# Four score buffers and another order of maxima and divisions in the short query tiles of an attention stage

### What is the reference?

```python
for s0 in range(0, S, Q_BLOCK):          # Q_BLOCK = 128
    e = s0 + Q_BLOCK
    s = jnp.einsum("bqhd,bkhd->bhqk", q[:, s0:e], k[:, :e]) * scale
    mask = jnp.arange(e)[None, :] <= (s0 + jnp.arange(Q_BLOCK))[:, None]
    p = jax.nn.softmax(jnp.where(mask, s, -jnp.inf), axis=-1)
    outs.append(jnp.einsum("bhqk,bkhd->bqhd", p, v[:, :e]))
```

### Which lines change?

Three things change, all for units of tiles 0 to 3 (`short`). The four PSUM banks of the scores are used as four buffers of one bank in place of two of two banks, and unit `n` takes bank `n % 4`. The plain scores of `n` then wait for the exponential of `n - 4`; the first units of tile 4 take two banks and wait for both of their last readers. And VectorE makes the maxima of `n` and `n + 1` before the divisions of `n - 2` and `n - 1`. The lists of TensorE and ScalarE keep their order, tiles 4 to 7 all of theirs.

```diff
--- before.py
+++ after.py
@@ -4003,6 +4003,7 @@
 
     groups = [(n, range(c, min(c + 4, units[n][0] + 1))) for n in range(len(units)) for c in range(0, units[n][0] + 1, 4)]
     first_group = [next(g for g, (m, _) in enumerate(groups) if m == n) for n in range(len(units))] + [len(groups)]
+    short = lambda n: units[n][0] < BANK // P
     copies = lambda g, which: len([x for x in range(g) if x % 2 == which])
     sem = lambda n: core.sem(f"{name}_{n}")
     s_done, masked, e_done = sem("scores_done"), sem("masked"), sem("exp_done")
@@ -4020,6 +4021,8 @@
         ls = sb("ls", [P, HELD, 2])
         bar = sb("bar", [P, P])
         ps = ctx.enter_context(nc.psum_tensor(f"{name}_ps", [P, 2, 2 * BANK], F32))
+        banks = ps[:].rearrange("p a (b n) -> p (a b) n", n=BANK)
+        scores = lambda n: banks[:, n % 4] if short(n) else ps[:, n % 2]
         ps_t = ctx.enter_context(nc.psum_tensor(f"{name}_ps_t", [P, 2, BANK], F32))
         ps_o = ctx.enter_context(nc.psum_tensor(f"{name}_ps_o", [P, H, MLA_V], F32))
         with nc.Block(no_gpsimd_drain=True) as block:
@@ -4032,10 +4035,15 @@
 
                 def plain_scores(n):
                     qt, h = units[n]
-                    if n >= 2:
+                    if short(n):
+                        if n >= 4:
+                            pe.wait_ge(e_done, n - 3)
+                    elif short(n - 2):
+                        pe.wait_ge(e_done, n - 2 if n % 2 == 0 else n - 1)
+                    else:
                         pe.wait_ge(e_done, n - 1)
                     for k in key_blocks(n):
-                        nc.tensor.matmul(ps[:, n % 2, k], qnT[:, h, qt * P:(qt + 1) * P], knT[:, h, k], start=True, stop=False)
+                        nc.tensor.matmul(scores(n)[:, k], qnT[:, h, qt * P:(qt + 1) * P], knT[:, h, k], start=True, stop=False)
 
                 def turned_scores(n):
                     qt, h = units[n]
@@ -4043,7 +4051,7 @@
                     for k in key_blocks(n):
                         for m in range(2):
                             r = slice(64 * m, 64 * m + 64)
-                            last = nc.tensor.matmul(ps[:, m, k], qrT[r, h // 2, qt * P:(qt + 1) * P], krT[r, h // 2, k],
+                            last = nc.tensor.matmul(scores(n + m)[:, k], qrT[r, h // 2, qt * P:(qt + 1) * P], krT[r, h // 2, k],
                                                     start=False, stop=True)
                             if k == last_block:
                                 last.then_inc(s_done, 1)
@@ -4105,7 +4113,7 @@
                     if n >= HELD:
                         act.wait_ge(turned, first_group[n - HELD + 1])
                         act.wait_ge(scaled, n - HELD + 1)
-                    nc.scalar.activation(p[:, b, 0:(qt + 1) * P], ps[:, n % 2, 0:(qt + 1) * P], ACT.Exp,
+                    nc.scalar.activation(p[:, b, 0:(qt + 1) * P], scores(n)[:, 0:(qt + 1) * P], ACT.Exp,
                                          bias=st[:, b, 1:2], scale=rq[:, qt, h:h + 1], accum_out=ls[:, b, 0:1]) \
                         .then_inc(e_done, 1)
 
@@ -4141,22 +4149,26 @@
                     qt, h = units[n]
                     b = n % HELD
                     dve.wait_ge(s_done, n + 1)
-                    diag = ps[:, n % 2, qt * P:(qt + 1) * P]
+                    diag = scores(n)[:, qt * P:(qt + 1) * P]
                     ch.link(V.tensor_tensor(diag, diag, bar[:], ALU.add))
-                    ch.link(V.reduce_max(st[:, b, 0:1], ps[:, n % 2, 0:(qt + 1) * P], AX_X))
+                    ch.link(V.reduce_max(st[:, b, 0:1], scores(n)[:, 0:(qt + 1) * P], AX_X))
                     V.scalar_tensor_tensor(st[:, b, 1:2], st[:, b, 0:1], -1.0, rq[:, qt, h:h + 1], ALU.mult, ALU.mult).then_inc(nb_ready, 1)
 
                 for n in range(0, len(units) + LAG + 2, 2):
                     if n > LAG:
                         read_results(n - LAG - 1)
+                    early = n < len(units) and short(n)
                     for m in range(2):
                         if LAG <= n < len(units) + LAG:
                             copy_turned(dve, V.tensor_copy, 1, n - LAG + m)
-                        if 2 <= n < len(units) + 2:
+                        if 2 <= n < len(units) + 2 and not early:
                             divide(n - 2 + m)
                     if n < len(units):
                         for m in range(2):
                             maximum(n + m)
+                    if n >= 2 and early:
+                        for m in range(2):
+                            divide(n - 2 + m)
                 dve.wait_ge(o_read, 2 * TT)
```

### Where does the old version spend its time?

The page is one execution under the profiler, slowest core; times in us unless marked ns, Lnnn a source line. Parts: engine busy times, 40 slices in busy tenths (PEclk is TensorE's granted clock), DMA queues, the critical chain, the costliest instruction groups (busy, mean ns, idle before and its releaser), DMA issues. The chain is left out here.

```text
span 3379.1 us, 41934 instructions
## 1 busy us (share of the span) xinstructions
PE 2882.8 (85%) x16732; PEld 1827.3 (54%) x16732; DVE 1291.4 (38%) x2499; ACT 868.7 (26%) x1446; POOL 309.8 (9%) x490
## 2 busy tenths in 40 slices
PE   5999989777969999994899989787898896878783
PEld 2888667656833333334777877344567772333231
DVE  5321078765731111116365212456554453111113
ACT  5211055573100000005355202233334210100001
POOL 0210000001001110102000000130001101111112
PEclk8999999988979999997999999998999997989897
DMA  7222198042379999976311312200003529999997
GB/s 275 55 81 81 44 412 327 12 164 97 118 287 383 405 405 392 405 322 248 93 46 42 100 60 87 75 11 1 1 1 131 182 97 386 420 420 421 418 414 302
DMA packets 201762, 694.42 MB, mean 206 GB/s; under 512 B 28883, under 2 KB 76934, under 8 KB 151670
## 3 DMA queue, kind: packets, MB, share of 16 engines
q1 hardware_dynamic: 161542, 587.46, 44.8%
q0 software_dynamic: 27520, 75.53, 5.8%
q10 hardware_dynamic: 12528, 29.01, 2.2%
HBM read 579.02 MB, written 138.07 MB: 212 GB/s over the span
## 5 line engine op out<-in xcount | busy, mean ns | idle before, releaser
L2421 PE MATMUL exp_ps_g<-exp_raw,exp_xT 128*32 128x512 f32 x3072 | 337.0, 596 | 9.5 <-ACT exp_xT L2467 9.5
L2725 PE MATMUL exp_ps_g<-exp_gu,exp_xT 128*64 128x512 f32 x992 | 255.1, 673 | 88.3 <-DMA exp_gu<-in_exp_w 83.1
L2421 PEld LDWEIGHTS exp_ps_g<-exp_raw,exp_xT 128*32 128x32 f32 x3072 | 116.8, 110 | 213.7 <-issue 199.3
L2725 PEld LDWEIGHTS exp_ps_g<-exp_gu,exp_xT 128*64 128x64 f32 x992 | 84.3, 154 | 239.3 <-issue 206.7
L724 PE MATMUL inproj_ps<-inproj_w_low,h1T_high 128*128 128x512 f32 (+1 forms) x448 | 178.8, 399 | 9.7 <-DVE inproj_w_low L434 9.7
L726 PE MATMUL inproj_ps<-inproj_w_high,h1T_high 128*128 128x512 f32 (+1 forms) x448 | 175.5, 392 | 0.0
L725 PE MATMUL inproj_ps<-inproj_w_high,h1T_low 128*128 128x512 f32 (+1 forms) x448 | 174.7, 390 | 0.0
L2445 PE MATMUL exp_ps_y<-exp_raw,exp_hT 128*32 128x512 f32 x1536 | 169.8, 592 | 0.8 <-DVE exp_hT L2511 0.8
L2504 DVE TENSOR_TENSOR exp_h<-exp_sg,exp_ps_g 128x512 f32<-128x512 f32 x24 | 26.0, 1085 | 341.9 <-ACT exp_sg L2473 341.9
L2893 DVE TENSOR_TENSOR exp_h<-exp_sg,exp_ps_g 128x256 f32<-128x256 f32 x32 | 19.6, 611 | 337.2 <-ACT exp_sg L2818 337.2
L2757 PE MATMUL exp_ps_y<-exp_dn,exp_hT 128*64 128x512 f32 x512 | 115.8, 592 | 1.5 <-DVE exp_hT L2900 1.5
(11 more groups left out here) (543 smaller groups left out, 5812.1 us busy)
## 6 DMA issues: line engine op xcount, KB each, us to landing
exp_gu<-in_exp_w SPq DMA_DIRECT2D x62, 2048.0 KB, 29.2
exp_raw<-in_expert_w_gate SPq DMA_DIRECT2D x64, 1024.0 KB, 16.6
exp_raw<-in_expert_w_up SPq DMA_DIRECT2D x64, 1024.0 KB, 16.7
exp_raw<-in_expert_w_down SPq DMA_DIRECT2D x64, 1024.0 KB, 15.0
exp_dn<-in_exp_w SPq DMA_DIRECT2D x32, 2048.0 KB, 27.1
scratch_y<-da_zero SPq DMA_DIRECT2D x1, 32768.0 KB, 149.5
scratch_y<-da_zero SPq DMA_DIRECT2D x1, 24576.0 KB, 67.8
open_slab<-in_w_ada SPq DMA_DIRECT2D x16, 1024.0 KB, 14.6
```

The source lines that it names most:

```text
L2421: last = nc.tensor.matmul(ps_g[lane, z], xT[:, n % 2, k, lane], raw[:, of_lane[l], j * F:(j + 1) * F], start=(k == 0), stop=(k == KD - 1))
L2725: last = nc.tensor.matmul(ps_g[side(e)], xT[:, m.par, k, side(e)], gu[:, m.buf, :, e, k, :], start=(k == 0), stop=(k == KD - 1))
```

### How long did it take before?

| | |
|---|---|
| median of 3 runs | 3392.04 us |
| the profiled execution's own time | 3380.64 us |
| its span, first to last instruction | 3379.1 us |
| its mean granted TensorE clock | 0.932 of full |
| TensorE busy | 2882.8 us (85%) |
| VectorE busy | 1291.4 us (38%) |
| ScalarE busy | 868.7 us (26%) |
| first matmul of the stage to the first scores of query tile 4 | 2294.9 to 2382.9 us |

### What did the forecast say?

Each cycle was bound by a hand-over ended by ScalarE's copy, then an unchanged TensorE run. Terms -2.27, +10.4 and +2.4 gave +10.5 us on 3392.04, so 3402.5 us; range 3395 to 3412.

### Did it help?

The kernel needs nearly the same time, 0.34% more.

The changed kernel takes 3401.41 us (median of 18 runs, 3394.22 to 3408.98) against 3391.77 us for the kernel before on the same chips (18 runs). The ratio is 1.0034 with a 95% interval of 1.0027 to 1.0042, which is +11.5 us (9.2 to 14.2): slower, and the forecast was 3402.5. Single executions of either kernel spread over some 12 to 15 us, so the finer measure in what follows is the length of the stage itself in the traces, from the first mask add of pair 0 to that of the last pair. It is 243.6 us before and 256.7 us after: +13.1 us. Two more traces of the changed kernel have 256.1 and 255.3. (The profiled spans differ by 17.4 us, but 7.7 of that had come up before the stage began, at 2303.83 in place of 2296.13, and 3.4 were given back behind it; the change touches neither part.)

A forecast was written before the change was run, and what follows sets the result against it.

The forecast's parts named there:

- The start: Stage start: second pair's mask add comes 1.47 us after the first instead of 3.74; -2.27 us, once.
- The link over the division: Tiles 0 to 3: transpose and the scores behind it wait for the later division; 0.70 us in 15 cycles, +10.4 us.
- the bounds of 6.8 and 12.0: Limits on the division's +10.4 us: 0.45 a cycle if scores hide (6.8), wider scores where tiles widen (12.0).
- the transpose's turn 0.21: Tile 0, TensorE: 0.21 us for the transpose after the division at 2.01, then scores 0.78, ending at 3.00.
- the copy branch: Tile 0: transpose, ScalarE copy, then product with V at 2.99 us after the mask add, beside 3.00 for the scores.
- The clock: Tiles 1 to 3: longer TensorE idle lets its clock fall to half; an eighth of 20 us taken, +2.4 us.
- an eighth of the twelve cycles at half clock: Share of the 20 us that half clock throughout tiles 1 to 3 would cost; +2.4 us.
- the clock swings: Rival: gap near 2 us each cycle, half clock in more than half of tiles 1 to 3; +20 us, 3412; chance 0.17.
- between 2320 and 2385 falls for long: Sign that the prediction is wrong: TensorE's granted clock falling for long between 2320 and 2385 us.
- The rival that ends faster: Rival: TensorE's whole 13.5 us wait for the exponential goes, if the division is ready in time; -13.5, 3378.5; chance 0.07.
- By itself this gains almost nothing per cycle: Four buffers alone: scores start earlier, but the product with V still starts at 2.34 us in tile 0.

The follow-up runs named there:

- fill_last: Changed kernel plus repeated, useless first-unit score matmuls in TensorE's gap in tiles 0 to 3 and in the cycle into tile 4; 3395.52 us, ratio 1.0018.
- swap: Changed kernel with the first unit's 128-feature scores moved ahead of the waiting transpose in TensorE's list, tiles 0 to 3; 3399.03 us, ratio 1.0026.
- buffers_only: Kernel before with only the four one-bank score buffers, VectorE's loop left in its old order; 3389.09 us, ratio 1.0000.

### Why was the prediction right?

The direction, the place and the size held: 3402.5 forecast, 3401.41 measured. The terms held less well than their sum, and that the two times lie within 1.1 us is partly luck: the interval of the difference is 9.2 to 14.2 us, and the stage itself grew by 13.1 where the sum had 10.5.

*The start.* Forecast -2.27; measured 1.47 against 3.74, exactly that.

*The link over the division.* The mechanism is as forecast: division at 1.65 and transpose at 2.01 in tile 0, at 3.01 in tile 3, where the sum had 2.01 and 3.00. The term was oversized, 0.70 us a cycle. Between the kernel before and fill_last, which has the changed order without the falls of the clock, the ten cycles from the third of tile 1 on are at full clock in both; they differ by 0.32 to 0.64 us, 0.49 in the mean. For fifteen cycles that is an estimated 7.3 us in place of 10.4, inside the bounds of 6.8 and 12.0. (The two stages differ by 4.0, or 6.3 without the start's 2.3. That is less, because a cycle of tile 1 was at half clock before, 5.45, and is not in fill_last, 4.66.) What the sum had wrong is "on TensorE the transpose's turn 0.21 (2307.12 to 2307.33) and the scores 0.78 (2307.33 to 2308.11): 3.00". In the trace of tile 0 the weight load of the scores follows that of the transpose by 0.04 us, not 0.21, when TensorE was idle before, and the scores then finish inside ScalarE's copy; the copy branch, 2.84, decides in tile 0 (it was given as 2.99, with 0.67 for a transpose's way to its copy that is 0.52 from an idle engine: 2312.39 to 2312.91). In tile 3 the branches are nearly level, and the product starts at 4.40 against 4.50 forecast. The swap run shows the same from the other side: with the scores out of the way the full-clock cycles don't shorten.

*The clock.* Undersized: +2.4 forecast. The changed kernel less fill_last is 256.7 - 247.6 = 9.1 us; against the kernel before, whose own half-clock cycle in tile 1 falls away, what is left of the 13.1 us for the clock is an estimated 13.1 + 2.3 - 7.3 = 8.1. The price of a fall was about right (by the table 1.4 to 1.9 us, and 0.85 in the first cycle of tile 1; forecast 1.1 to 2.0); its frequency was not. I took an eighth of the twelve cycles at half clock; the trace has five stretches, and five to six of the 15 cycles carry the excess. The rival "the clock swings" was the better picture of this term and had it at 12 us. One of the prediction's own signs of being wrong was a granted clock that "between 2320 and 2385 falls for long", and it came: three of the five stretches lie there, 17 of 65 us. So on the clock the prediction failed by its own test, though its total held. That the two errors are of opposite sign is luck: -3.1 for the link and +5.7 for the clock.

*The rival that ends faster.* It needed the division to end by 1.46 after the mask add; it ends at 1.94. buffers_only adds that even without this, the freed wait is worth nothing: it moves on to the copy, 21.8 us of it. The prediction said so ("By itself this gains almost nothing per cycle"), and it held: the whole stage gains 1.0 us, 1.2 of it at the start. The -2.27 us that stood under the buffers' name needs both parts of the change.

### What carries over to other kernels?

More buffers free an engine only if its list asks for the freed work before it asks for something later: the four buffers alone gave 1 us, the scores moved ahead of the transposes in TensorE's own list brought the stage to 1.4 us under the kernel before, and only with both transposes ahead of both products too did it fall by 21 us of 244. Before moving an instruction behind others on one engine, look who stands in front of what in the lists of the engines that wait for it. And where TensorE's wait grows from about one to about two microseconds in each cycle, as here, the clock can cost as much as the longer wait itself (an estimated 8.1 us beside 7.3).

### What did the runs show of the hardware that I had not expected?

TensorE was faster with more to do: two extra matmuls in each gap brought 9.3 us back by the medians (3401.41 to 3392.10), 7.3 us of it in the stage, and there all of it through the granted clock. But about the same idle time cut in two (swap, 1.23 + 0.57 us) did not hold the clock, and the longest single wait of tiles 1 to 3 (2.21 us) did not make it fall. And of a float32 transpose and the scores behind it in tile 0, at half clock, both weight loads go out within 0.04 us of each other when TensorE was idle before, where one follows the other by 0.21 in the middle of a run.
